# Six weight loads moved ahead of a norm piece in GpSimd's order, and the down loads one or two gates sooner

## The chip, the cores and the metric

The kernel runs on all eight cores of one Trainium2 chip, and each core computes one of the eight batch entries on its own: no core waits for another. A core has five engines with queues of their own: TensorE (PE, matmuls), VectorE (DVE), ScalarE (ACT), GpSimd (POOL) and SyncE (SP). Work on them is ordered by semaphores. The metric is the device time of the slowest core in microseconds (us).

## The reference, cut to what matters

One hybrid decoder layer over x (8 x 4096 x 1024, float32). First a mixer, then a gated MLP with a causal convolution of width 3 on the gate, then a last norm:

```python
u = rmsnorm(h, norm_mix_w); proj = u @ w_in            # 1024 -> 2816
o_hg  = silu(gate) * rmsnorm(hgrn2(q, k, v, log_f))    # 4 recurrent heads, chunks of 64
o_att = sliding_window_attention_with_sinks(q, k, v)   # 8 heads, window 128
h = h + concat(o_hg, o_att) @ w_out
v = rmsnorm(h, norm_ffn_w)
gate = causal_depthwise_conv(v @ w_gate, conv_w, conv_b)   # 1024 -> 2816, 3 taps
h = h + (silu(gate) * (v @ w_up)) @ w_down                 # 2816 -> 1024
return rmsnorm(h, final_norm_w)
```

## The kernel before, in words

The 4096 positions of a core are cut into eight supertiles of 512. The first phase runs the mixer over all eight and writes h to a scratch tensor `h_mid` in HBM. The second phase runs the MLP over the same eight: 22 chunks of 128 of the 2816 hidden channels, each with a gate matmul group and an up matmul group (eight matmuls of 128x128 by 128x512 each, line L750), then the down matmuls (L760).

The order of each engine's work is written out by hand in strings of tokens: `FIRST`, `PERIOD`, `LATE`, `LAST` for the first phase and `SECOND` for the second. `make_plan` (L312) turns them into one list of pieces for each engine by `piece_of` (L217) and `second_piece` (L288), and each engine's program walks its list in that order. No piece overtakes another on its engine. The seam of the two phases is already interlaced: the first twelve chunks of supertile 0 (`CHUNKS_EARLY = 12`) are worked off inside `LAST`, and `second_piece` leaves them out of `SECOND` for supertile 0.

Tokens that matter here, all on supertile 0 of the second phase unless said otherwise:

- `G16` on PE is the gate matmul group of chunk 16, `U16` its up group, `D` are the down matmuls.
- `G16` on ACT copies the gate out of PSUM (L896); `S` is the silu (L902).
- `G16` on POOL copies two carried columns in (L1139) and out (L1142) and does the first tap of the convolution (L1145). The VectorE pieces `V` do the two other taps (L1012, L1014), and `K` multiplies by the up result (L1024).
- `m3` on POOL is the last gating product of the mixer (L1131); `y20` to `y31` are the last output matmuls (L739) and, on DVE, their additions (L1007).
- `N0` and `N1` are norm pieces for the next supertile: a square with a sum on ACT (L782), then on POOL an addition and a power (L1098, L1100), which wait for ACT; `C0` on DVE (L925) scales by the result.
- `Wg8`, `Wu8` to `Wg10`, `Wu10` are the last six loads of w_gate and w_up, one for two chunks each: `Wg8` holds the gate weights of chunks 16 and 17. `Wd0` to `Wd11` are the twelve loads of w_down. All are DMAs that GpSimd issues (L1093).

The weights of the second phase land in SBUF places that hold first-phase tiles until those have been read, so each load waits for the last reader of its place (`WB_AFTER`, L325). For `Wg8`, `Wu8`, `Wg9` and `Wu9` it is the last recurrent output matmul (`o` of supertile 7, subtile 3), for `Wg10` and `Wu10` piece `m3` itself, and for most w_down loads the last output matmul (`ho`). These loads read bf16 copies that eighteen transfers (`s_pre`) wrote to HBM during the first phase, so 512 KB each are written to SBUF.

On PE, supertile 0 of `SECOND` begins with G12 G13 G14 G15 G16 U12 U13 G17 U14 G18. A gate group waits for its weights (`s_wb`), its PSUM bank (`bank_wait`) and the transposed input. The bank of G16 was last held by G13, that of G17 by G14, that of G18 by G15 (`PAIRS`, L184), and each is free once ACT has copied it out.

Of the kernel before, what the change touches and what calls it, by code (L numbers as in the profile page):

```python
# [125 lines left out]
""",  # L126
    "pool": """
s0 G0 G1 s1 x00 x01 x10 G2 G3 x11 m0 G4 x20 s2 G5 G6 x21 x30 x31 s3 G7 m1 Wu6 Wg7 Wu7 m2 G8 G9
G10 m3 G11
""",  # L130
    "sp": """
zp w2 z0 z1 w3 z2 z3
# [17 lines left out]
E21 E30 H2 E31  # L150
""",
    "pool": """
G0 G1 N0 G2 G3 G4 G5 G6 G7 G8 G9 G10 G11 Wg8 G12 Wu8 Wg9 G13 Wu9 Wg10 Wu10 Wd0 Wd6 G14 Wd1 Wd7 G15 Wd2 Wd8
G16 Wd5 Wd11 G17 Wd3 Wd9 G18 Wd4 Wd10 G19 N1 G20 G21 F0 N2 F1 N3 F2 F3
""",
    "sp": """
# [48 lines left out]
def norm_key(n):  # L205
    return (0, n // 4, n % 4) if n < 32 else (1, (n - 32) // 4, n % 4)


def norm_no(k, t, s):
    return 32 * k + 4 * t + s  # L210
# [77 lines left out]
def second_piece(tok, t):  # L288

    kind, nums = tok.rstrip("0123456789"), tok[len(tok.rstrip("0123456789")):]  # L290
    n = int(nums) if nums else 0
    if kind in OF_CHUNK:
        return (OF_CHUNK[kind], t, n) if t > 0 or n >= CHUNKS_EARLY else None
    if kind in ("Wg", "Wu", "Wd"):
        return ("wb", kind[1], n) if t == 0 else None
    if kind == "D":
        return ("down", t, int(nums[0]), int(nums[1])) + DOWN_PARTS[nums[0] == "0"][int(nums[2])]
    if kind == "E":
        return ("down_ev", t, int(nums[0]), int(nums[1]))
    if kind in ("HP", "XP"):  # L300
        return ({"HP": "final_c", "XP": "ost"}[kind], t - 1, 3) if t > 0 else None
    if kind in ("F", "H", "X", "Q"):
        return ({"F": "final", "H": "final_c", "X": "ost", "Q": "hr"}[kind], t, n)
    if t == NST - 1:
        return None
    if kind == "B":
        following = norm_no(1, t + 1, n) + 2
        return ("xl",) + norm_key(following) if following < 64 else None
    return ({"N": "na", "C": "nc", "A": "nt"}[kind], 1, t + 1, n)


def make_plan(engine):  # L312
    words = [(w, -1) for w in FIRST[engine].split()]
    for t in range(NST - 1):
        words += [(w, t) for w in (LATE if t == NST - 2 else PERIOD)[engine].split()]
    words += [(w, NST - 1) for w in LAST[engine].split()]
    plan = [piece_of(w, t) for w, t in words]
    for t in range(NST):
        plan += [second_piece(w, t) for w in SECOND[engine].split()]
    plan += [("final_c", NST - 1, 3), ("ost", NST - 1, 3)]  # L320
    return [p for p in plan if p]
# [971 lines left out]
```

## Time and profile before

| | us |
|---|---|
| median of three runs (lowest, highest) | 1455.36 (1455.01, 1456.04) |
| the profiled execution's own time | 1453.96 |
| its span on the slowest core, core 2 | 1452.4 |
| spans of all eight cores | 1446.1 to 1452.4 |
| TensorE busy | 1410.9 (97%) |
| VectorE / ScalarE / GpSimd busy | 805.3 / 662.9 / 612.3 |

Between the span and the profiled execution's time lie 1.56 us of start and end. Groups of instructions are named by their line in the kernel. In the timelines a row gives the start in us from the begin of the span, the length of the merged group in us, the engine, the line, the operation, how many instructions are merged, and in square brackets how long the engine sat idle before it and what released it.

### The profile page before, as it was taken

The page shows a single profiled execution, that of the slowest core. Times are in us where ns is not written, and L with a number is a line of the kernel's source. Part 1 is how long each engine was busy: PE and PEld are TensorE (multiplying, and loading weights), DVE is VectorE, ACT ScalarE, POOL GpSimd, SP SyncE. Part 2 cuts the span into 40 slices and gives each one's busy share as a digit, 9 for nine tenths or more (in the row PEclk, how much of TensorE's full clock was granted, in tenths as well). Part 3 has the DMA queues.
Part 4 walks back from the last instruction along what each step waited for, and adds up shares of the span by engine and source line. Part 5 has one row for each costly group of instructions (what it writes and reads, how often), then busy time and mean ns, then how long its engine had stood idle before and what let it go on. Part 6 is the DMA issues. An engine that isn't in the chain of part 4 may idle for free.

```text
span 1452.4 us, 25315 instructions; the slowest of 8 cores (1446.1 to 1452.4 us)
## 1 busy us (share of the span) xinstructions
PE 1410.9 (97%) x7709; PEld 668.2 (46%) x7858; DVE 805.3 (55%) x1230; ACT 662.9 (46%) x1204; POOL 612.3 (42%) x979
## 2 busy tenths in 40 slices
PE   3999999999999999999999999999999999999998
PEld 1545455455454544444444444444444444444443
DVE  3376655756557475536635645745644644654652
ACT  3887777777778675223313313413322323322322
POOL 3274554736546465425415414514424423422430
PEclk9999999999999999999999999999999999999999
DMA  9987677686765896760050051041033024023002
GB/s 187 195 153 186 138 183 154 157 172 140 187 146 153 155 191 172 227 193 15 1 174 30 1 159 44 2 129 60 15 95 95 15 59 131 15 59 102 30 1 87
DMA packets 127476, 160.11 MB, mean 110 GB/s; under 512 B 93808, under 2 KB 93936, under 8 KB 127344
## 3 DMA queue, kind: packets, MB, share of 16 engines
q1 hardware_dynamic: 117824, 124.40, 31.4%
q0 software_dynamic: 9520, 34.08, 13.0%
q8 instruction: 66, 1.08, 0.3%
q14 instruction: 66, 0.54, 0.1%
HBM read 128.05 MB, written 42.47 MB: 117 GB/s over the span
## 4 chain that ended last, share of the span: by engine, by line
PE 95%; DMA 2%; issue 1%; DVE 1%; POOL 0%; ACT 0%; SPq 0%; DVEq 0%; POOLq 0%; ACTq 0%
PE ps L750 41%; PE ps L760 21%; PE ps L629 15%; PE ps L739 7%; PE ps L660 4%; PE ps L711 1%; DMA wi<-w_in 1%; PE ps L721 1%; PE ps L650 1%; PE ps L639 1%; DMA xr<-x 1%; PE ps L681 1%; PE ps L693 1%; DMA wg<-w_gate_cast 1%; PE ps L700 0%
## 5 line engine op out<-in xcount | busy, mean ns | idle before, releaser
L750 PE MATMUL ps<-uT,wg 128*128 128x512 bf16 x1380 | 315.9, 380 | 4.4 <-DMA wg<-w_gate_cast 2.6
L750 PE MATMUL ps<-uT,wu 128*128 128x512 bf16 x1378 | 315.3, 379 | 1.5
L760 PE MATMUL ps<-wd,actT 128*128 128x512 bf16 x1380 | 305.0, 379 | 1.5
L629 PE MATMUL ps<-uT,wi 128*128 128x512 bf16 x998 | 233.9, 382 | 3.4 <-DMA wi<-w_in 1.6
L750 PEld LDWEIGHTS ps<-uT,wg 128*128 128x128 bf16 x1408 | 137.2, 98 | 169.3 <-issue 5.3
L760 PEld LDWEIGHTS ps<-wd,actT 128*128 128x128 bf16 x1408 | 137.4, 98 | 166.5
L750 PEld LDWEIGHTS ps<-uT,wu 128*128 128x128 bf16 x1408 | 137.0, 98 | 165.9 <-issue 0.9
L1145 POOL TENSOR_SCALAR R<-R,csts 128x512 f32<-128x512 f32 x176 | 163.5, 929 | 86.8 <-ACT R L902 86.0
L1024 DVE TENSOR_TENSOR actT<-ps,R 128x512 bf16<-128x512 f32 x176 | 120.3, 688 | 139.5 <-PE ps L750 104.0
L896 ACT ACTIVATE R<-ps 128x512 f32<-128x512 f32 x176 | 104.1, 592 | 203.6 <-DVE R L1014 147.8
L902 ACT ACTIVATE R<-R 128x512 f32<-128x512 f32 x176 | 108.9, 627 | 187.1 <-DVE R L1014 148.3
L1012 DVE SCALAR_TENSOR_TENSOR R<-R,csts,R 128x512 f32<-128x512 f32 x176 | 135.8, 772 | 78.6 <-POOL R L1145 78.5
L629 PEld LDWEIGHTS ps<-uT,wi 128*128 128x128 bf16 x1024 | 97.4, 98 | 117.1 <-issue 10.4
L1014 DVE SCALAR_TENSOR_TENSOR R<-R,csts,R 128x512 f32<-128x512 f32 x176 | 135.3, 769 | 19.0 <-DVE R L1012 0.9
L786 ACT ACTIVATE ubf<-xr 128x1024 bf16<-128x1024 f32 x32 | 33.8, 1057 | 235.3 <-DVE xr L1030 235.3
L1098 POOL TENSOR_SCALAR stat<-stat 128x1 f32<-128x1 f32 x56 | 12.9, 230 | 281.0 <-ACT ubf L786 263.8
L1030 DVE TENSOR_TENSOR xr<-ps,xr 128x512 f32<-128x512 f32 x64 | 42.8, 688 | 133.5 <-PE ps L760 108.0
L739 PE MATMUL ps<-wo,mixT 128*128 128x512 bf16 x489 | 112.8, 379 | 1.0 <-issue 0.2
L1142 POOL COPY carry<-R 128x2 f32<-128x2 f32 x176 | 68.4, 389 | 90.9 <-ACT R L896 79.9
L1131 POOL TENSOR_TENSOR rs<-rs,gsil 128x512 f32<-128x512 f32 x32 | 42.0, 1313 | 88.2 <-ACT rs L887 88.2
L1139 POOL COPY R<-carry 128x2 f32<-128x2 f32 x176 | 47.9, 272 | 66.7 <-DVE R L1014 66.7
L868 ACT ACTIVATE PT<-ps 128x512 bf16<-128x512 f32 x126 | 67.9, 592 | 14.8 <-PE ps L711 14.6
(123 smaller groups left out, 1528.0 us busy)
## 6 DMA issues: line engine op xcount, KB each, us to landing
xr<-x SPq DMA_DIRECT2D x34, 512.0 KB, 5.0
h_mid<-xr SPq DMA_DIRECT2D x32, 512.0 KB, 4.5
xa<-h_mid SPq DMA_DIRECT2D x32, 512.0 KB, 5.1
xr<-h_mid SPq DMA_DIRECT2D x32, 512.0 KB, 3.9
out<-xr SPq DMA_DIRECT2D x32, 512.0 KB, 2.7
xa<-x SPq DMA_DIRECT2D x30, 512.0 KB, 4.7
wi<-w_in POOLq DMA_DIRECT2D x11, 512.0 KB, 16.8
w_down_cast<-w_down POOLq DMA_DIRECT2D x10, 512.0 KB, 6.8
```

The source lines that it names most:

```text
L629: ins = mm(ps[bank[piece][0]][:, 0:T], lhsT=wt[:, kc, m * P:(m + 1) * P], rhs=uT[t % 2][:, kc, :], start=(kc == 0), stop=(kc == KC - 1))
L739: ins = mm(ps[bank[piece][0]][:, 0:512], lhsT=mixT[:, kc, s * P:(s + 1) * P], rhs=wo[nh * 2 + kc // 4][:, kc % 4, :], start=(kc == 0), sto ...
L750: ins = mm(ps[bank[piece][0]][:, 0:T], lhsT=wbt[w][:, kc, m * P:(m + 1) * P], rhs=vT[:, kc, :], start=(kc == 0), stop=(kc == KC - 1))
L760: ins = mm(ps[bank[piece][0]][:, 0:512], lhsT=actT[:, c, s * P:(s + 1) * P], rhs=wbt[w][:, c % 4, :], start=(c == 0), stop=(c == NFC - 1))
L868: act(out=PT[:, s % 2, mi * 2 + kvh, :], in_=ps[BANK_A[kvh]][:], func=AF.Exp).then_inc(sems["ex%d" % kvh], 1)
L896: act(out=Gb[c % 2][:, 2:T + 2], in_=ps[bank[piece][0]][:], func=AF.Copy).then_inc(sems["gb"], 1)
L902: act(out=slb[c % 2][:, 0:T], in_=cA[c % 2][:, 0:T], func=AF.Silu).then_inc(sems["sl"], 1)
L1012: stt(out=ca, in0=G[:, 1:T + 1], scalar=convw[:, c, 1:2], in1=ca, op0=ALU.mult, op1=ALU.add).then_inc(sems["cv1"], 1)
L1014: stt(out=ca, in0=G[:, 0:T], scalar=convw[:, c, 0:1], in1=ca, op0=ALU.mult, op1=ALU.add).then_inc(sems["cv2"], 1)
L1024: tt(out=actT[:, c, :], in0=ps[bank[("up", t, c)][0]][:], in1=slb[c % 2][:, 0:T], op=ALU.mult).then_inc(sems["act"], 1)
L1142: eng.tensor_copy(out=carry[:, c, :], in_=G[:, T:T + 2]).then_inc(sems["gc"], 1)
L1145: eng.tensor_scalar(out=ca, in0=G[:, 2:T + 2], scalar1=convw[:, c, 2:3], scalar2=convb[:, c:c + 1], op0=ALU.mult, op1=ALU.add).then_inc(se ...
```

## The change

Only the GpSimd order and the function that reads it are touched. The six loads leave `SECOND` and stand in `LAST`, `Wg8` between `m3` and `G11` and the other five behind `G11`. So they are issued in front of `N0`. The w_down loads stay in `SECOND`, but `Wd0 Wd6` now follow `G12` (they followed the six loads behind `G13`), `Wd1 Wd7` follow `G13` instead of `G14`, and `Wd2 Wd8` stay behind `G15`. The rest of the order is the same. Since no `Wg` or `Wu` is left in `SECOND`, `second_piece` reads only `Wd`.

```diff
@@ LAST["pool"]
 s0 G0 G1 s1 x00 x01 x10 G2 G3 x11 m0 G4 x20 s2 G5 G6 x21 x30 x31 s3 G7 m1 Wu6 Wg7 Wu7 m2 G8 G9
-G10 m3 G11
+G10 m3 Wg8 G11 Wu8 Wg9 Wu9 Wg10 Wu10
@@ SECOND["pool"]
-G0 G1 N0 G2 G3 G4 G5 G6 G7 G8 G9 G10 G11 Wg8 G12 Wu8 Wg9 G13 Wu9 Wg10 Wu10 Wd0 Wd6 G14 Wd1 Wd7 G15 Wd2 Wd8
+G0 G1 N0 G2 G3 G4 G5 G6 G7 G8 G9 G10 G11 G12 Wd0 Wd6 G13 Wd1 Wd7 G14 G15 Wd2 Wd8
 G16 Wd5 Wd11 G17 Wd3 Wd9 G18 Wd4 Wd10 G19 N1 G20 G21 F0 N2 F1 N3 F2 F3
@@ def second_piece(tok, t):
-    if kind in ("Wg", "Wu", "Wd"):
-        return ("wb", kind[1], n) if t == 0 else None
+    if kind == "Wd":
+        return ("wb", "d", n) if t == 0 else None
```

## Rows read from the trace of the kernel before

**Rows 1.** The page's chain that ended last, share of the span by engine.

```profile
PE 95%; DMA 2%; issue 1%; DVE 1%; POOL 0%; ACT 0%; SPq 0%; DVEq 0%; POOLq 0%; ACTq 0%
```

**Rows 2.** Waits of TensorE, core 2: total us, times, longest.

```profile
PE ps L750 <- DMA wg<-w_gate_cast: 2.6, 1, 2.6
```

**Rows 3.** Timeline of TensorE, core 2, at the stall.

```profile
571.06 6.85 PE L750 MATMUL ps<-uT,wg 128*128 128x512 bf16 x31
580.52 3.30 PE L750 MATMUL ps<-uT,wg 128*128 128x512 bf16 x8 [2.61 <-DMA wg<-w_gate_cast]
583.65 3.62 PE L750 MATMUL ps<-uT,wu 128*128 128x512 bf16 x15
```

**Rows 4.** Two stretches, core 2: length, five engines' busy us, granted clock, DMA share, GB/s.

```profile
580.50:583.70 3.20, 3.18 (x9) 1.15 (x10) 0.00 (x0) 1.62 (x4) 2.94 (x9) 0.55 0.98 279
583.70:600.00 16.30, 16.19 (x75) 7.36 (x76) 10.53 (x15) 4.46 (x8) 10.12 (x19) 1.00 0.99 327
```

**Rows 5.** Timeline of GpSimd, core 2, around the norm piece.

```profile
561.82 1.27 POOL L1131 TENSOR_TENSOR rs<-rs,gsil 128x512 f32<-128x512 f32 x1 [4.11 <-ACT rs L887]
...
564.52 0.77 POOL L1145 TENSOR_SCALAR R<-R,csts 128x512 f32<-128x512 f32 x1
571.84 0.25 POOL L1098 TENSOR_SCALAR stat<-stat 128x1 f32<-128x1 f32 x1 [6.55 <-ACT ubf L782]
...
572.80 0.66 POOL L1093 DMA_DIRECT2D wg<-w_gate_cast  x1
...
575.25 0.58 POOL L1093 DMA_DIRECT2D wu<-w_up_cast  x1
...
588.06 0.18 POOL L1139 COPY R<-carry 128x2 f32<-128x2 f32 x1 [2.69 <-DVE R L1014]
```

**Rows 6.** The same timeline earlier: first and last of eleven loads issued together.

```profile
491.53 0.59 POOL L1093 DMA_DIRECT2D wg<-w_gate  x1
...
499.37 0.56 POOL L1093 DMA_DIRECT2D wg<-w_gate  x1
```

**Rows 7.** Loads of w_gate at 570 to 574, of w_down at 579 to 585: us to landing.

```profile
DMA to landing us min/median/max: 7.5/7.5/7.5
...
DMA to landing us min/median/max: 10.9/13.1/13.9
```

**Rows 8.** Loads of w_down at 590 to 600: us to landing.

```profile
DMA to landing us min/median/max: 6.2/6.9/7.5
```

**Rows 9.** The stretch into which the loads move, columns as in rows 4.

```profile
566.00:572.00 6.00, 5.95 (x29) 2.71 (x28) 4.24 (x7) 2.22 (x4) 0.16 (x1) 1.00 0.22 87
```

**Rows 10.** Timeline of ScalarE, core 2: gates of chunks 13 and 14 copied out.

```profile
574.61 0.60 ACT L896 ACTIVATE R<-ps 128x512 f32<-128x512 f32 x1 [1.13 <-POOL carry L1142]
577.16 0.60 ACT L896 ACTIVATE R<-ps 128x512 f32<-128x512 f32 x1 [1.95 <-DVE R L1014]
```

**Rows 11.** Timeline of VectorE, core 2: a tap of chunk 11, the product of chunk 12.

```profile
568.27 0.74 DVE L1012 SCALAR_TENSOR_TENSOR R<-R,csts,R 128x512 f32<-128x512 f32 x1
...
585.72 0.69 DVE L1024 TENSOR_TENSOR actT<-ps,R 128x512 bf16<-128x512 f32 x1 [5.90 <-PE ps L750]
```

**Rows 12.** Timeline of TensorE at the same stall, core 1.

```profile
579.26 1.89 PE L750 MATMUL ps<-uT,wg 128*128 128x512 bf16 x8 [1.86 <-DMA wg<-w_gate_cast]
```

**Rows 13.** The same, core 4.

```profile
579.24 3.43 PE L750 MATMUL ps<-uT,wg 128*128 128x512 bf16 x8 [2.56 <-DMA wg<-w_gate_cast]
```

**Rows 14.** The same, core 6.

```profile
578.64 3.57 PE L750 MATMUL ps<-uT,wg 128*128 128x512 bf16 x8 [3.29 <-ACT R L896]
582.01 4.74 PE L750 MATMUL ps<-uT,wu 128*128 128x512 bf16 x16
```

**Rows 15.** Spans and mean granted clock by core.

```profile
core 1: 1449.8 us, clock 0.997
...
core 4: 1451.4 us, clock 0.996
...
core 6: 1451.9 us, clock 0.995
```

## The prediction

> **What bounds the kernel now.** I read the page's chain first. TensorE holds 95% of it [rows 1], so time is gained or lost only where TensorE's stream of matmuls opens or closes. Next the waits of TensorE: past the first 60 us of start there is one of more than half a microsecond on core 2, 2.6 us for a w_gate load [rows 2]. The timeline places it. The merged gate group of chunks 12 to 15 starts at 571.06, then TensorE is idle for 2.61 us and starts G16 at 580.52, so it could have started at 577.91 [rows 3]. The missing load is `Wg8`.
>
> The stall costs more than its length. G16's eight matmuls cover 3.30 us [rows 3] where the same eight cover 1.89 us on core 1 [rows 12], and the granted clock is 0.55 of full in the 3.2 us from 580.5, a mix of the 1.2 GHz level with a little of 2.4 GHz, and 1.00 again after [rows 4]. That is 1.41 us more. The U12 and U13 groups behind it take 3.62 us [rows 3], the full-clock length.
>
> Why is `Wg8` late? GpSimd finishes `m3` at 563.09 and the tap of G11 at 565.29, then sits idle for 6.55 us in front of `N0`, which waits for ScalarE's square; `N0` starts at 571.84 and `Wg8` goes out only at 572.80 [rows 5], landing 7.5 us later [rows 7], at 580.3. The load itself has waited for nothing else: its place was free, by the recurrent output matmuls, before `m3` could run. In the stretch from 566 to 572 the DMA engines are 22% busy [rows 9].
>
> All cores are independent, so the slowest one decides. The same stall was 1.86 us on core 1 with no slow matmuls behind it [rows 12], 2.56 us on core 4 and 3.29 us on core 6 with slow ones [rows 13, 14]. On core 6 the view names ScalarE as releaser, but with the load equally late.
>
> **The change part by part.**
>
> *Wg8 behind m3.* It is issued from 563.09 instead of 572.80, 9.7 us sooner. Landing is bounded by the fastest loads, 6.2 us [rows 8], and by loads issued into a full queue, at most 13.9 us [rows 7]: it lands between 569.3 and 577.0. I take 7.5 us, the value of the same load, since the queues are emptier than then: 570.6. Even the upper end is in front of 577.91, so the DMA wait is gone and 7.3 us of slack take its place.
>
> *What is late next for G16.* Its PSUM bank, which ScalarE frees by copying out chunk 13: done at 574.61+0.60=575.21 [rows 10], 2.7 us ahead of need. Chunk 13's copy waits for its own matmuls and for GpSimd's G11, long done. So G16 starts at 577.91.
>
> *What the six issues cost GpSimd.* One issue is 0.56 to 0.66 us by the rows that show one [rows 5, 6], and eleven of them fit in the 8.40 us from 491.53 to 499.93, at most 0.76 each with whatever lay between [rows 6]. I take 0.6. `Wg8` in front of G11 moves G11's tap from 565.29 to about 565.9; VectorE reads it at 568.27 [rows 11], because it is busy with output additions till then. That costs nothing, with 2.4 us of cover left. The other five take 5 x 0.6 = 3.0 us, 565.9 to 568.9, in the 6.55 us idle time in front of `N0`. 2.9 us of cover are left. `N0` and so `C0` on VectorE start as before. Without this cover each microsecond would delay `N0`, G12 and the taps of chunk 12.
>
> *Behind N0.* One issue of 0.66 us leaves GpSimd's way in front of G12, and in front of G13 two issues (`Wu8`, `Wg9`) are replaced by two (`Wd0`, `Wd6`), in front of G14 five by two. GpSimd's pieces G12 to G14 come out 0.7 us or more sooner. `Wd6` waits for the last output matmuls, which end at about 571.1, just ahead of the gate group [rows 3], so no added wait stops the queue, and the places of `Wd0`, `Wd1`, `Wd7` are free by then too. VectorE and ScalarE get their inputs no later than before.
>
> *The matmul groups after G16.* With G16 at 577.91 and 1.73 us for each group of eight (3.62 for sixteen less 1.89 for eight, [rows 3, 12]), G17 wants its bank at 577.91 + 3 x 1.73 = 583.1. ScalarE frees it with chunk 14, before at 577.16+0.60=577.76 [rows 10]: 5.3 us of slack. From there the elementwise chain followed TensorE: VectorE sat 5.90 us idle for U12 until 585.72 [rows 11], and GpSimd sat 2.69 us idle in front of G16 until 588.06 [rows 5]. Both waits are for things that move up with TensorE, so they move up with it.
>
> *The w_down loads.* They come earlier by the 4 us of TensorE at least, the first four by more. In the old order the first six met a backlog (10.9 to 13.9 us to landing, [rows 7]), the last six did not (6.2 to 7.5, [rows 8]). With six of the eighteen loads moved out of the crowded stretch (98 and 99% busy, [rows 4]) the backlog shrinks, so what the down matmuls wait for is not later relative to them. I cost this at 0; SyncE's queue is passed by nothing, and its stores of h have no reader near.
>
> *The clock.* The low stretch stood directly behind the idle time on core 2 [rows 3, 4] and not behind the 1.86 us of core 1 [rows 12]. By the Trainium skill, page TensorE: Matmul & The Clock Gate, Part 1, the throttled state is the default and it is activity that releases it; by that rule the whole 1.41 us goes with the idle time, and by a reading in which the drop is a matter of load and falls somewhere anyway only the 2.61 us would go.
>
> The sum for core 2: 2.61 + 1.41 = 4.02 us. For core 6: 3.29 + (3.57 - 1.89) + (4.74 - 3.62) = 6.09 us [rows 12 to 14]. For core 4: 2.56 + (3.43 - 1.89) = 4.10. For core 1: 1.86. The spans become 1452.4 - 4.02 = 1448.4, 1451.9 - 6.1 = 1445.8, 1451.4 - 4.1 = 1447.3 and 1449.8 - 1.9 = 1447.9 [rows 15]: core 2 stays the slowest. Nothing of it is given back later, since TensorE had no further wait of the kind to the end of the span [rows 2].
>
> The profiled execution took 1453.96 us, its span and 1.56 us around it; it becomes 1449.9. The median of the runs, 1455.36, lies 1.40 us above the profiled one. I subtract the same 4.0 and forecast 1451.3. The low end takes core 6's price of 6.09 as the one that the timed executions carry: 1449.3. A change within 0.2%, 2.9 us, can't be told from none here.
>
> **The rivals.**
>
> *Only the wait goes, not the slow matmuls.* Then the gain is 1.86 (core 1's stall) to 2.61 us, and the time is 1452.8 to 1453.5. For it: core 1 shows no slow matmuls at this place, and if a core like it is the slowest in the timed runs, its own smaller stall is all that can go. Against: cores 2, 4 and 6, which have the slow matmuls, are 1.6 to 2.6 us behind core 1 [rows 15]. By itself this counts as no change. Chance 0.14.
>
> *Another wait takes over at G16 or G17.* Place: the ScalarE copies of chunks 13 and 14. They would have to slip by over 2.7 or 5.3 us. For it: four engines form this chain with waits of 1 to 2 us on each other [rows 10]. Against: everything in front of it on GpSimd gets earlier. If G13's copy slips to where the load was, little is gained: 1453 to 1455.4, I take 1454. Chance 0.06.
>
> *Slower: GpSimd is held in the five back-to-back issues.* They then delay `N0`, G12 and the whole chain. The bounds of one issue are 0.56 us as seen and 7.5 us if each had to wait for the one before to land [rows 5 to 7]. Cover is 6.55 us in front of `N0`, 5.3 us in front of G17, and 4.0 us of gain: 15.9 us, so it decides from 2.6 us for each of the six. At 7.5 us the six take 45, and the kernel gets 45 - 15.9 = 29 us slower. Against: of the eleven the last still took 0.56 us with ten in flight [rows 6]; I stay at that row. The Trainium skill, page SBUF — State Buffer, section SBUF: two separate sides, speaks against the change: GpSimd can't write its descriptors while VectorE holds the port pair they share, and it gives about 3.1 us in place of 0.62 for such a transfer. An estimate from this page, six at 3.1, would be 18.6 us and end 2.7 us slower. The issues of this trace do not bear it out, with at most 0.66 us [rows 5, 6]. Chance 0.04, and 0.01 for slower in ways that I don't see.
>
> **How the numbers follow.** Forecast case (gain 2.9 to 6.1 us) 0.75, only the wait 0.14, another wait 0.06, slower 0.05. So faster 0.75, same 0.20, slower 0.05. The range runs from 1449.3 to 1453.8: it holds the forecast case, the first rival and part of the second.
>
> **What would show it.** On every core `Wg8` is issued directly behind `m3`, around 563 on core 2, and the wait for `w_gate_cast` is gone from TensorE's list. `N0` starts within 0.3 us of where it did, relative to the last output matmuls. G12 to G16 run on one another without a gap at clock 1.00. The down matmuls begin without a wait, 4 us sooner. The spread of the eight spans shrinks, since cores 2, 4 and 6 gain more than core 1. I am wrong if G16 waits for ScalarE, if a slow stretch stands at another place of the second phase, or if the five issues take over 6 us.

## The result, and the profile after

| | before | changed |
|---|---|---|
| median of seven executions, us | 1454.92 | 1450.20 |
| ratio, 95% interval | | 0.9961 (0.9950 to 0.9971) |
| profiled execution, us | 1453.96 | 1450.20 |
| spans of the eight cores, us | 1446.1 to 1452.4 | 1446.1 to 1448.7 |

Ratios, means and spreads here and below leave out the executions in which the cores of one die ran slower at a lower clock, of either kernel; the medians are over all.

The change is faster, 0.39%, clear of the 0.2% that can be told. The forecast of 1451.3 us with a gain of 4.0 was too small: the ratio times 1454.92 is 1449.2 us, a gain of 5.7 us (4.2 to 7.3), and that lies 0.1 us under the low end of the range. The miss is small against what is known: the interval runs from 1447.6 to 1450.7 us, and the median itself, 1450.20, lies inside the range.

The chain that ended last, changed kernel, by engine and by line, answers to [rows 1]:

```profile
PE 95%; DMA 3%; DVE 1%; issue 0%; POOL 0%; ACT 0%; SPq 0%; DVEq 0%; POOLq 0%; ACTq 0%
PE ps L750 42%; PE ps L760 20%; PE ps L629 15%; PE ps L739 8%; PE ps L660 4%; PE ps L711 1%; DMA wi<-w_in 1%; PE ps L721 1%; PE ps L650 1%; PE ps L639 1%; DMA xr<-x 1%; DMA uT<-ubf 1%; PE ps L681 1%; PE ps L700 0%; PE ps L693 0%
```

TensorE still sets the end, and `wg<-w_gate_cast` is no longer in the chain. TensorE's waits on core 2 of the changed kernel, complete (engine and line, what for, total us, times, longest); the row that stood in [rows 2] is gone:

```profile
PE ps L617 <- DVE ubf L925: 15.3, 4, 10.5
PE ps L660 <- DMA wi<-w_in: 5.5, 1, 5.5
PE ps L629 <- DMA wi<-w_in: 1.1, 1, 1.1
PE ps L629 <- DVE uT L929: 1.1, 1, 1.1
PE ps L700 <- DVE Z L989: 0.3, 1, 0.3
PE ps L750 <- ACT R L896: 0.2, 1, 0.2
```

TensorE's timeline on core 2, changed kernel, answers to [rows 3]:

```profile
570.65 8.80 PE L750 MATMUL ps<-uT,wg 128*128 128x512 bf16 x40
579.28 3.62 PE L750 MATMUL ps<-uT,wu 128*128 128x512 bf16 x16
582.73 1.89 PE L750 MATMUL ps<-uT,wg 128*128 128x512 bf16 x8
```

G12 to G16 are now one row of forty matmuls without a gap, and G17 starts 12.08 us after G12. Before, on the same core, it was 587.10 less 571.06, or 16.04 us, which gives a difference of 3.96. The row of before holds 31 of 32 matmuls. On the six cores that show all 32 the row starts 0.16 to 0.17 us before the end of the row ahead of it, on core 2 it starts 0.06 us behind that end, so the missing record is most likely the first. With its 0.22 us the difference is 4.18, beside the 4.02 of the forecast.

GpSimd's timeline on core 2, changed kernel, answers to [rows 5] (this execution runs 0.2 us ahead of the one of before at this place):

```profile
561.62 1.27 POOL L1131 TENSOR_TENSOR rs<-rs,gsil 128x512 f32<-128x512 f32 x1 [4.10 <-ACT rs L887]
562.84 0.60 POOL L1093 DMA_DIRECT2D wg<-w_gate_cast  x1
563.45 0.20 POOL L1139 COPY R<-carry 128x2 f32<-128x2 f32 x1
563.77 0.56 POOL L1142 COPY carry<-R 128x2 f32<-128x2 f32 x1
564.33 0.76 POOL L1145 TENSOR_SCALAR R<-R,csts 128x512 f32<-128x512 f32 x1
565.04 0.58 POOL L1093 DMA_DIRECT2D wu<-w_up_cast  x1
565.63 0.53 POOL L1093 DMA_DIRECT2D wg<-w_gate_cast  x1
566.15 0.53 POOL L1093 DMA_DIRECT2D wu<-w_up_cast  x1
566.67 0.53 POOL L1093 DMA_DIRECT2D wg<-w_gate_cast  x1
567.18 0.53 POOL L1093 DMA_DIRECT2D wu<-w_up_cast  x1
571.66 0.25 POOL L1098 TENSOR_SCALAR stat<-stat 128x1 f32<-128x1 f32 x1 [3.95 <-ACT ubf L782]
```

The six loads are out by 567.7, and 3.95 us of idle time are left in front of `N0`, which starts at its old place. The tap of G11 ends at 565.09, not a tenth later than before once the 0.2 us are taken off. The landing of `Wg8`, the view of the loads of w_gate from 562 to 563:

```profile
DMA to landing us min/median/max: 4.0/4.0/4.0
```

### The profile page after: what moved, and what is told of

Its sections match the earlier page's. It is cut to its first block, busy times and chain, and to the rows that moved or that the text cites. A ratio compares the mean times of both kernels' runs of the same rounds, so it can differ in the third digit from the quotient of the medians.

```text
span 1448.7 us, 25464 instructions; the slowest of 8 cores (1446.1 to 1448.7 us)
## 1 busy us (share of the span) xinstructions
PE 1419.0 (98%) x7858; PEld 669.7 (46%) x7858; DVE 806.4 (56%) x1230; ACT 664.0 (46%) x1204; POOL 609.4 (42%) x979
## 4 chain that ended last, share of the span: by engine, by line
PE 95%; DMA 3%; DVE 1%; issue 0%; POOL 0%; ACT 0%; SPq 0%; DVEq 0%; POOLq 0%; ACTq 0%
PE ps L750 42%; PE ps L760 20%; PE ps L629 15%; PE ps L739 8%; PE ps L660 4%; PE ps L711 1%; DMA wi<-w_in 1%; PE ps L721 1%; PE ps L650 1%; PE ps L639 1%; DMA xr<-x 1%; DMA uT<-ubf 1%; PE ps L681 1%; PE ps L700 0%; PE ps L693 0%
## 5 line engine op out<-in xcount | busy, mean ns | idle before, releaser
L629 PE MATMUL ps<-uT,wi 128*128 128x512 bf16 x1024 | 237.9, 382 | 0.9 <-DVE uT L929 0.9
L629 PEld LDWEIGHTS ps<-uT,wi 128*128 128x128 bf16 x1024 | 97.8, 99 | 116.4 <-issue 10.1
L739 PE MATMUL ps<-wo,mixT 128*128 128x512 bf16 x512 | 117.3, 379 | 0.0
```

The lines of the kernel that those rows point to most:

```text
L629: ins = mm(ps[bank[piece][0]][:, 0:T], lhsT=wt[:, kc, m * P:(m + 1) * P], rhs=uT[t % 2][:, kc, :], start=(kc == 0), stop=(kc == KC - 1))
L739: ins = mm(ps[bank[piece][0]][:, 0:512], lhsT=mixT[:, kc, s * P:(s + 1) * P], rhs=wo[nh * 2 + kc // 4][:, kc % 4, :], start=(kc == 0), sto ...
```

## The experiments

The theories as they stood before the runs: **A**, the gain is the stall at G16 with the slow matmuls behind it, and what is timed is the worst of eight cores. **B**, part of the gain comes from where the loads stand (earlier w_down loads, emptier DMA engines). **C**, a microsecond of stall costs a microsecond and the clock is a matter of its own.

**The changed kernel again, twice.** No edit.

> The changed kernel again, timed in five rounds with the spans of every core. Theory A (the gain is the stall at G16 and the slow matmuls behind it, and the timed runs of before carry more of these than the profiled one did, because each run is decided by the worst of eight cores): 1449.4 to 1450.3 us, ratio 0.9960 to 0.9972, and in the runs of before the excess over 1452.4 us of span shows as a wider spread of the cores. Theory B (some of the gain is from the earlier w_down loads and the emptier DMA queues): the same time, so this run is the base for the next three.

Measured: median 1448.76 us against 1454.52, ratio 0.9965 (0.9953 to 0.9978). The median is 0.6 us under the expected 1449.4, the ratio inside.

> The changed kernel once more, so that the next kernels stand beside it on the same chip. Theory A: ratio to before 0.9960 to 0.9972, the spans of the cores 1444 to 1449 us, where those of before reach 1453 and more.

Measured: 1449.33 against 1454.78, ratio 0.9963 (0.9950 to 0.9975). The spans of the changed kernel's cores are 1443.3 to 1449.3 us, those of before 1444.6 to 1456.1. These two runs also give every core's span in every timed execution, of both kernels, in us:

```
                                   executions  mean core  sd of cores  mean of the slowest of 8
before, beside the first repeat        18       1449.49      2.35          1452.56
changed, first repeat                   5       1446.22      0.95          1447.48
before, beside the second repeat       20       1449.55      2.38          1452.90
changed, second repeat                  6       1446.39      1.12          1447.97
```

A core gains 3.2 to 3.3 us in the mean, but the slowest of eight gains 4.9 to 5.1, because the spread of the cores is more than halved. This is the point at which the forecast was too small.

**Wg8 alone moved.**

```diff
-G10 m3 Wg8 G11 Wu8 Wg9 Wu9 Wg10 Wu10
+G10 m3 Wg8 G11
-... G11 G12 Wd0 Wd6 G13 Wd1 Wd7 G14 G15 Wd2 Wd8
+... G11 G12 Wu8 Wg9 G13 Wu9 Wg10 Wu10 Wd0 Wd6 G14 Wd1 Wd7 G15 Wd2 Wd8
```

> One part of the change alone: Wg8 stands behind m3, the other five w_gate and w_up loads and all w_down loads stand where they were before, behind N0. Theory A: the DMA wait of TensorE at G16 is gone and with it the slow matmuls, so the whole gain is there: 1449.4 to 1450.3 us, within 0.5 us of the changed kernel. Theory B: 0.7 to 1.7 us slower than the changed kernel (1450.8 to 1451.9), since the other loads still crowd the stretch from 573 to 605 us.

Measured: 1449.45 us, ratio 0.9968 (0.9956 to 0.9981); slowest of eight 1447.94 in the mean of five executions, against 1447.48 for the whole change beside it. No core of the profiled execution waits at G16. One load of the six carries the gain; what is left for the others is too small to be told.

**The w_down loads put back, the six loads moved.**

```diff
-... G11 G12 Wd0 Wd6 G13 Wd1 Wd7 G14 G15 Wd2 Wd8
+... G11 G12 G13 Wd0 Wd6 G14 Wd1 Wd7 G15 Wd2 Wd8
```

> The changed kernel with only the w_down loads put back: Wd0 Wd6 behind G13 and Wd1 Wd7 behind G14 as before, the six w_gate and w_up loads as in the change. Theory A: the w_down part of the change is worth nothing, the time is within 0.5 us of the changed kernel. Theory B: some of the gain was theirs, 0.7 us or more slower than the changed kernel.

Measured: 1448.99 us against 1449.33 for the changed kernel beside it, ratio 0.9962 (0.9949 to 0.9974). The second part of the change is worth nothing that can be seen, as costed.

**Two runs that changed nothing.** The edit was to put U12, or U12 and U13, in front of G16 by replacing the text `G16 U12 U13` in TensorE's order. In the string a line break stands between U12 and U13, so the text wasn't found, and both kernels issue exactly the instructions of before.

> The kernel before with only TensorE's order changed, on supertile 0: U12 in front of G16. It puts 1.73 us of matmuls over the wait for Wg8 and moves no load. Theory A (slow matmuls are the price of the longer idle times alone): the stalls of 1.27 to 3.29 us shrink to 0 to 1.6 us, no core shows slow matmuls there, and the time is 0.3 to 1.6 us above the changed kernel, 1450.1 to 1451.6. Theory C (the price is the idle time alone and the clock falls as often as before): the gain is the 1.73 us that are covered, 1453.2 us. Theory B also expects a remainder, 1451 us or more.

> The kernel before with only TensorE's order changed, on supertile 0: U12 and U13 in front of G16, 3.45 us of matmuls over the wait for Wg8, no load moved. Theory A: no stall at G16 on any core (the longest was 3.29 us), no slow matmuls, and the full gain without any load moved: 1449.4 to 1450.4 us. Theory B: 0.7 to 1.7 us above the changed kernel, 1450.8 to 1451.9, since the loads are where they were. A new wait could come at G17, whose order behind U13 is unchanged: then 1 to 2 us more.

Measured: ratios 1.0011 (1.0001 to 1.0022) and 1.0002 (0.9993 to 1.0010). They say nothing on the theories as meant, but they show how far two kernels with the same instructions come apart: 0.1% in the ratio, and 1.4 and 0.4 us in the mean of the slowest of eight. They also give two more profiled executions of the old order, 24 cores with that of before. For each core I read the idle time at G16, the extra length of the merged rows of G16, U12 and U13 over the 1.89 and 3.62 us of full clock, and the time from the start of G12 to the start of G17, which is 12.08 us without a stall. The idle time runs from 1.07 to 3.80 us with a mean of 2.22. Eight of the cores have slow matmuls behind it, with 1.4 to 2.8 us more, after idle times of 2.25 to 3.80 us. Of the other 16, eleven were idle for less than 2.25 us and five for 2.45 to 3.29. The longest of these five is on core 7 of the first of the two runs (TensorE's timeline; the line numbers are one higher, for the line added):

```profile
568.44 7.07 PE L751 MATMUL ps<-uT,wg 128*128 128x512 bf16 x32
578.81 1.89 PE L751 MATMUL ps<-uT,wg 128*128 128x512 bf16 x8 [3.29 <-ACT R L897]
580.53 3.62 PE L751 MATMUL ps<-uT,wu 128*128 128x512 bf16 x16
```

and core 7 of the second:

```profile
580.13 3.57 PE L751 MATMUL ps<-uT,wg 128*128 128x512 bf16 x8 [3.54 <-DMA wg<-w_gate_cast]
583.50 4.64 PE L751 MATMUL ps<-uT,wu 128*128 128x512 bf16 x16
```

The first has full-length matmuls after 3.29 us of idle time, where core 6 of before had slow ones after the same 3.29 [rows 14]. So the price of one and the same stall is 3.3 us or over 6 us, as it falls. Idle time and slow matmuls come to 2.9 us for a core in the mean (2.22 and 0.64), beside the 3.2 to 3.3 us that a core gained. With all of the extra over 12.08 us taken off each core's span, 1443.9 to 1448.4 us are left on the 24 cores, mean 1446.3; the changed kernel's cores have 1446.1 to 1448.7 in the profiled execution and 1444.1 to 1448.1, mean 1446.2, in the first repeat. So the stall with its slow matmuls is the difference, to within a few tenths of a microsecond.

**U12 truly ahead, and U12 and U13 ahead.** The kernel before, no load moved:

```diff
+order = " ".join(SECOND[engine].split())
+if t == 0 and engine == "pe":
+    order = order.replace(" G16 U12 U13 ", " U12 G16 U13 ")   # the second run: " U12 U13 G16 "
```

> The kernel before with only TensorE's order changed on supertile 0: U12 now truly in front of G16, 1.73 us of matmuls over the wait for Wg8; no load moved. Theory A (the loss is the idle time plus slow matmuls that only longer idle times bring, and the slowest of eight cores decides): a core's stall shrinks from 1.1 to 3.8 us to 0 to 2.1 us, slow matmuls become rare, no core exceeds 1450.5 us by much, and the time is 0.5 to 1.8 us above the changed kernel, ratio to before 0.9970 to 0.9985, that is more than the 1.73 us covered. Theory C (one microsecond of cover is worth one): the gain is 1.7 us at most, ratio 0.9988 or above.

Measured: 1451.44 us against 1454.12, ratio 0.9979 (0.9970 to 0.9989). The stalls are 0, 0, 0, 0.28, 0.50, 0.52, 1.20 and 2.34 us. The slowest of eight fell from 1452.63 to 1449.69 in the mean, 2.9 us for 1.73 us of cover, and the mean core gained 2.5 us where its stall shrank by 1.6. The ratio is in A's range and outside C's, but its interval reaches C's edge of 0.9988, and the slowest of eight came apart by 1.4 us in one of the two kernels above that are alike. What speaks against C is the other observation, that slow matmuls stand only behind idle times. One core still had the slow matmuls, core 0. Its timeline of TensorE:

```profile
579.79 2.39 PE L754 MATMUL ps<-uT,wg 128*128 128x512 bf16 x8 [2.34 <-DMA wg<-w_gate_cast]
581.97 3.12 PE L754 MATMUL ps<-uT,wu 128*128 128x512 bf16 x8
584.92 1.89 PE L754 MATMUL ps<-uT,wg 128*128 128x512 bf16 x8
```

and four stretches of it as length, busy us, granted clock, DMA share and GB/s:

```profile
579.70:580.80 1.10, 1.01 (x5) 1.00 1.03 272
581.90:583.40 1.50, 1.50 (x5) 0.50 1.00 284
581.90:584.80 2.90, 2.90 (x9) 0.56 1.02 294
584.80:600.00 15.20, 15.20 (x72) 1.00 0.98 328
```

Here the clock falls after TensorE has begun again, in the midst of the gate group: 1.00 in the first 1.1 us and 0.50 from 581.9, 2.39 us for eight matmuls, then 3.12 for the next eight. The low stretch comes only behind idle times (9 cores here and above, and none of the 48 profiled cores of the runs without a stall), but it need not begin with the first matmul.

> The kernel before with only TensorE's order changed on supertile 0: U12 and U13 truly in front of G16, 3.45 us of matmuls over the wait for Wg8; no load moved. Theory A: next to no stall is left (at most 0.4 us), no slow matmuls, ratio to before 0.9960 to 0.9972 as for the changed kernel. Theory B (part of the gain is the place of the loads as such, in the emptier stretch): 0.7 us or more above that, ratio 0.9972 to 0.9985.

Measured: 1449.43 us, ratio 0.9967 (0.9955 to 0.9979), like the changed kernel. `Wg8` is in no core's list of waits; on cores 1 and 4 G16 starts 0.3 and 0.2 us behind its undisturbed time. TensorE on core 0:

```profile
568.74 7.07 PE L754 MATMUL ps<-uT,wg 128*128 128x512 bf16 x32
575.65 3.62 PE L754 MATMUL ps<-uT,wu 128*128 128x512 bf16 x16
579.10 3.62 PE L754 MATMUL ps<-uT,wg 128*128 128x512 bf16 x16
```

The same gain comes with all loads where they stood: the mean core has 1446.24 us, the changed kernel's 1446.22 and 1446.39. So B's 0.7 us and more is not there, and a smaller remainder couldn't be told: what counts is that TensorE has work while `Wg8` is on its way.

**Wg8 one gate later.** `N0 G12 Wg8 Wu8 Wg9 G13` in place of `N0 Wg8 G12 Wu8 Wg9 G13`.

> The kernel before with Wg8 one gate later in GpSimd's order, behind G12 instead of in front of it: it goes out 1.8 to 2.0 us later. Theory A: the stall at G16 grows to 3 to 5.5 us on every core, slow matmuls follow on most cores (1.4 to 3 us each), and the time rises by more than the 1.9 us: 2.5 to 4.5 us, ratio 1.0017 to 1.0031. Theory C: by 1.9 us, ratio 1.0013. If the stall were harmless (hidden by what comes later), the ratio would be 1.0000.

Measured: 1455.26 us against 1454.12, ratio 1.0005 (0.9996 to 1.0014), slowest of eight 0.95 us later in the mean. That is too small for A; C's 1.0013 is just inside the interval. One of the eleven executions has 0.35 of the 0.95 us by itself: its core 0 waited twice 5.0 us for w_in at the start of the kernel. The stalls were 1.50 to 3.11 us, mean 2.64, only 0.4 more than the 2.22 of the old order, and one core of eight had slow matmuls. GpSimd's timeline on core 2:

```profile
570.98 0.25 POOL L1098 TENSOR_SCALAR stat<-stat 128x1 f32<-128x1 f32 x1 [6.55 <-ACT ubf L782]
...
574.08 0.66 POOL L1093 DMA_DIRECT2D wg<-w_gate_cast  x1
```

The load goes out 3.10 us behind the start of `N0` (0.96 before, [rows 5]), 2.14 us later, but lands in 5.5 us in place of 7.5 [rows 7]. On the eight cores it took 4.2 to 5.8 us, against 5.9 to 8.7 with a mean of 7.1 on the 24 cores of the old order. It gets back most of the delay in flight. My fixed landing time was wrong, and the next run asks why.

**SyncE's load of h moved away.** The kernel before, on supertile 0 of SyncE's order `XP A0 A1 Q0 Q1` in place of `Q0 XP A0 A1 Q1`.

> The kernel before with one move on SyncE, on supertile 0: the first load of h (Q0, 512 KB, issued within 0.1 us of Wg8) goes out behind two transposes, 40 us later. It asks why Wg8 takes 5.8 to 8.9 us to land in the kernel before and 3.8 to 4.0 us in the changed one. Theory D (Wg8 shares the DMA engines with this load): landing falls to 4.5 to 6.5 us, the stall by 1.3 to 2 us on every core, slow matmuls become rare, ratio to before 0.9970 to 0.9985. Theory E (the stores of h and the two loads behind Wg8 are what slow it): landing and stall stay, ratio 0.9995 to 1.0010. The load of h has slack: its reader comes 46 us after.

Measured: median 1454.94 us, ratio 0.9987 (0.9976 to 0.9998), and the mean core span falls from 1449.55 to 1447.31. In the profiled execution `Wg8` lands in 4.8 to 7.1 us on the eight cores, mean 5.6, where the mean was 7.1 in the old order, and the stalls are 0, 0, 0, 0.39, 0.65, 1.17, 1.50 and 2.26 us, mean 0.75. That is D for landing and stall; the ratio is 0.0002 beyond its range, and the interval also reaches into E's. The Trainium skill, page Trainium Kernel Development and Optimization, section Key Constraints, says that transfers of all issuing engines run on the same 16 DMA engines and interleave; this run agrees, since a load on SyncE's queue moved a load on GpSimd's by 1.5 us in the mean. The rest up to the 4.0 us of the changed kernel stays open; SyncE's stores of h, issued from 568.4 on, are the candidate, and moving those wasn't tried.

**The first loads of the kernel, on top of the change.** After the change TensorE's longest waits are at the start. Two tries:

```diff
-L0 L1 L8 L9 L6 L7 L4 L5 L10 b0 b1 b2 L2 L3 b3
+L0 L8 L9 L1 L6 L7 L4 L5 L10 b0 b1 b2 L2 L3 b3     # first
+L0 L8 L9 L1 L6 L7 L4 L5 L10 L2 L3 b0 b1 b2 b3     # second
```

> The changed kernel with one swap in the very first loads: L8 and L9 (the value weights, for which TensorE waits 3.7 to 5.5 us before its 40th us) go out in front of L1. If these loads land in the order of their issue, they come about one load earlier, TensorE's wait at L660 shrinks by 2 to 4 us and f2, which needs L1, is now the one that may wait 0 to 2 us: 1 to 3 us faster than the changed kernel. If all of them share the DMA engines evenly, within 0.5 us of the changed kernel. If L1 becomes the late one for f2, slower by 1 to 2 us.

Measured: 1457.16 us, ratio 1.0018 (1.0009 to 1.0027), 8 us over the changed kernel and outside all three cases expected. On core 3 (waits of TensorE):

```profile
PE ps L629 <- DMA wi<-w_in: 11.8, 2, 9.1
PE ps L660 <- DMA wi<-w_in: 1.5, 1, 1.5
```

The value weights' wait did shrink, from 4.3 us on core 3 of the changed kernel to 1.5, but a wait of 2.6 us for f2 came up, and the gate weights were then 9.1 us late. On the eight cores TensorE's longest wait for w_in at L629 is 2.5 to 9.1 us.

> A second try at the first loads, on top of the changed kernel. The swap alone (L8 L9 in front of L1) cut TensorE's two waits before its 40th us from 4 to 5.5 us to about 4.3 us, but on several cores the gate weights L2 and L3, issued at 46.5 to 50 us behind three GpSimd pieces, came 9 us late for g0. Here L2 and L3 are issued with the others, behind L10, at about 19 us. If it was their issue that was late, the 9 us wait is gone and the kernel is 1 to 2.5 us faster than the changed kernel, ratio to before 0.9945 to 0.9962. If the load queue as a whole is too full, they only push others back: 0.9962 or above.

Measured: 1451.06 us against 1456.34 on a chip where both are slower, ratio 0.9960 (0.9944 to 0.9976). The 9 us wait is gone. That doesn't show that a late issue was its cause: with the swap alone the gate weights went out at 46.59 us on core 3, sooner than the 50.94 of the changed kernel beside it, but took 18.6 to 21.8 us to land where those took 7.4 to 9.6. What slowed them is open; issued at 19 us they are there in time. But a wait of 2.1 to 3.1 us for ScalarE comes in (core 1, waits of TensorE), and nothing is gained over the changed kernel that could be told:

```profile
PE ps L629 <- ACT aqT L843: 3.1, 1, 3.1
PE ps L629 <- DMA wi<-w_in: 2.9, 1, 2.9
```

## Why the prediction was right or wrong

**The bound, and the place.** Right. The removed row of TensorE's waits and G12 to G16 in one row show it, and one load alone gives the gain.

**The price on a core.** Right in its terms: 4.02 us forecast and 4.18 measured on core 2. The sum for core 4 left out the 0.18 us by which its up groups were longer (3.80 for 3.62), so it should have read 4.28. That core 2 came out at 1448.1 us, with 1448.4 forecast, is in part luck, as cores 1 and 4 ended 1.5 and 1.2 us under their forecasts. The slowest core has 1448.7 as core 5: which core is slowest changes from execution to execution, and "core 2 stays the slowest" had no ground.

**The step that failed.** "I subtract the same 4.0 and forecast 1451.3": the size of the gain in the timed executions. The prediction saw that they lay 1.40 us above the profiled one and treated this as a constant that stays. It is not. Each execution of before draws eight stalls, of 1.1 to 3.8 us, each with or without up to 2.8 us of slow matmuls, and shows the worst; the profiled one was shorter than all seven timed ones of the result. With the stall gone the draw is gone: a core gains 3.2 to 3.3 us, the slowest of eight 4.9 to 5.1. Of the 1.0 us over the forecast 4.0, 0.2 to 0.5 is that the slowest core before is longer in the mean (1452.6 and 1452.9) than in the profiled execution (1452.4), and 0.4 to 0.9 that the slowest core after is shorter (1447.5 and 1448.0) than core 2's 1448.4. Another 0.4 us of the distance to the measured median is that the median of before itself came out at 1454.92 over seven executions in place of 1455.36 over three. The profiled execution's own sum, 1449.9, was the better forecast of the median, 0.3 us off. The range had core 6's 6.09 us as its low end and just missed the value that the ratio gives.

**The landing of Wg8.** Mis-sized. I took 7.5 us between 6.2 and 13.9, and it was 4.0 on core 2 and 3.8 to 4.0 on the eight cores, under the lower bound. The rows in reach were all of loads in company. It changed nothing here, since even 13.9 would have done.

**GpSimd's side.** The delay of G11 was put at 0.6 us and was none. The issue of `Wg8` now stands where the first of G11's two copies ran beside VectorE, and the copies took 0.20 and 0.56 us in place of the 0.65 and 0.73 of before:

```profile
563.03 0.65 POOL L1139 COPY R<-carry 128x2 f32<-128x2 f32 x1
563.81 0.73 POOL L1142 COPY carry<-R 128x2 f32<-128x2 f32 x1
```

The reading that VectorE takes this tap late "because it is busy with output additions till then" was not right: it was idle for 2.51 us there, waiting for an output matmul that stands ahead in its order. The cover was there all the same. The cover in front of `N0` was put at 2.9 us and was 3.95. The held issue did not come: six issues took 0.53 to 0.60 us. But this run hardly puts it to the test, as VectorE's timeline on core 2 shows:

```profile
562.18 1.26 DVE L1012 SCALAR_TENSOR_TENSOR R<-R,csts,R 128x512 f32<-128x512 f32 x1
567.47 0.69 DVE L1007 TENSOR_TENSOR xr<-ps,xr 128x512 f32<-128x512 f32 x1 [2.51 <-PE ps L739]
```

Only the issue of `Wg8` stands wholly beside a VectorE instruction; VectorE was idle while most of the other five went out. In the kernel before, the three issues from 572.80 to 576.36 stood mostly beside one, with 0.66, 0.58 and 0.53 us. The Trainium skill, page SBUF — State Buffer, section SBUF: two separate sides, describes the lock-out for VectorE instructions that take the shared port pair, and no issue in these rows was held.

**The w_down loads at 0.** Right, by the run with them put back.

**"Nothing of it is given back later".** Nearly right. On core 5 of the changed kernel G0 of supertile 1 waits 0.84 us for the transposed input, a wait that core 2 of before did not have:

```profile
643.75 5.34 PE L750 MATMUL ps<-uT,wg 128*128 128x512 bf16 x24 [0.84 <-DMA uT<-ubf]
```

It is on one core of eight, and on none in the two repeats; with U12 and U13 ahead, where no load was moved, one core waits 1.1 us there, so it comes with the earlier TensorE and not with the moved loads. "SyncE's queue is passed by nothing" was true of the order only: the load of h goes out at 577.77 in place of 572.76, since the stores of h ahead of it now share the engines with six loads and take 8.5 us to land in place of 2.9. It is read long after.

**The clock.** The low stretch was an effect of the idle time: the profiled executions without a stall (this kernel, its repeats, `Wg8` alone, the w_down loads put back, U12 and U13 ahead) have none at this place, and from 590 to 1439 us no core of the changed kernel has 3 us with a granted clock under 0.97. The rule of the Trainium skill, page TensorE: Matmul & The Clock Gate, Part 1, that activity releases the throttle, agrees with this. The first rival, that only the wait goes, falls. The other rivals did not come up.

## What to carry to other kernels

Where a program's time is that of the slowest of several independent cores, and a stall varies between them, the gain from removing it is more than its mean: read the stall on every core, and forecast the slowest core after the change rather than subtract a difference from the median. A load in an engine's ordered queue should be issued where its buffer comes free, and not behind a wait for another engine that it doesn't need; where it can't be, a group of matmuls that is ready, put in front of the consumer, does the same.

## What the runs showed of the hardware

- A 512 KB load that GpSimd issues lands in 3.8 to 5.3 us (mean 4.0, 40 cores) where it goes out behind `m3`, with the DMA engines 28% busy in its first 2.2 us on core 2, and in 5.9 to 8.7 us (mean 7.1, 24 cores) beside SyncE's stores and load of h and the loads behind it, with 85% busy over its 7.5 us on core 2.
- After 2.34 us of idle time TensorE's clock fell to half only when it was running again, in the midst of eight matmuls; after 3.29 us it fell on one core and not on another.
- A copy of 128x2 on GpSimd took 0.17 to 0.20 us with no VectorE instruction over most of its length and 0.56 to 0.77 us beside one (core 2 of both kernels, 562 to 578 us).
